# Tile 1's input projection among tile 0's chunk steps, and sample states multiplied one by one through six buffers

## The chip, the cores and the metric

One Trainium2 chip, eight cores, the same program on each. A core takes one prompt sequence and 16 of the 128 samples; the cores do not talk to each other. The metric is the device time in microseconds of the slowest core. TensorE is PE in the profile, VectorE DVE, ScalarE ACT, GpSimd POOL, and SyncE SP; SPq and POOLq are the sequencers that issue DMAs.

## What is computed

One step of a two-layer decoder on a prompt (2048 tokens plus 16 meta tokens, width 1024) and on samples (8 new tokens each, with states). Layer 0 mixes by a gated delta rule, layer 1 by windowed means; each is followed by a gated feed-forward layer with a short convolution. The mixer of layer 0, on which the change works, is cut down here:

```python
proj = jnp.einsum('bld,de->ble', h, w_in)              # q, k, v, gate z, two logits a head
qkv_c = silu(causal_dwconv(conv_prev, qkv, conv_w))    # four taps
q, k = l2norm(q) * DK ** -0.5, l2norm(k)
beta, g = sigmoid(b_logit), -exp(A_log) * softplus(a_logit + dt_bias)
G = cumsum(g)                                          # in a chunk
T = inverse(eye + strict(beta * (k k^T) * decay))
U, W = T (v * beta), T (k * beta * exp(G))
v_new = U - W S                                        # S: state of the head, 128 x 128
o = (q exp(G)) S + ((q k^T) * decay) v_new
S = S * exp(G_last) + (k exp(G_last - G))^T v_new
out = (rmsnorm(o) * silu(z)) w_out
```

For a sample, S is the state handed in (`state_gdn_rec`, eight heads of 128 x 128 float32, 512 KB a sample), and it is handed back updated.

## The kernel before

The tokens of a core are six tiles (`TILES`): 272, four times 384, and 256 prompt tokens with the 128 sample tokens. The activations of a tile stand channel by token in one of three buffers `xT`, its normed copy in one of three `U`, so tile k uses number k % 3.

A tile goes through stages: load and input projection P (32 output tiles of 128 channels, eight matmuls each), chunk steps, output projection O, feed-forward up and down (U0, D0), mixer of layer 1 (M), feed-forward again (U1, D1). The program runs for each tile k stage A (O, U0, D0 of tile k), stage B (M of tile k beside P of tile k + 2) and stage C (U1, D1 of tile k). Each engine's program is written out by Python generators, and `weave` takes so many chunk steps of the next tile between the units of a stage: a unit has a weight (13 for an up tile, 14 for a projection slot, 18 for a down tile), and steps are dealt out evenly by weight. `parts` says over which stages a tile's chunk steps go: tile 1's over stage A of tile 0; tile j's over C of tile j - 2 and A of j - 1; the last tile's also over B and C of j - 1. Tile 0's chunk steps are woven only into the 31 slots of tile 1's load (`LOAD_SLOTS`). Then comes the projection of tile 1 by itself, and `*_decay(1, 2)` and `(1, 3)`.

A chunk step is one product of a job in `chunk_schedule`. A job is 128 tokens (16 for the meta tokens, or the 128 sample tokens). Its A steps build T: decay matrices (g, d), transposes (k, v), products (kq, kk), and for seven levels (four for 16 tokens, three for 8-token samples) y, b and t, each in two halves of four heads. Each product takes a PSUM bank from a ring (`c_take`: banks 4 and 5 for A steps, 6 and 7 for state steps) and must wait until the reader named by `reader_of` has emptied it: VectorE for y, kq, kk, k and v, ScalarE for g, d, li, b, t and w. The B steps update the state and write the output. Operations of an engine run in the order in which they are written.

The sample job's B steps (`B_S`) are: c0 to c15, at which GpSimd issues the load of one sample's state with a cast to bfloat16 into one of sixteen buffers `SS16` (L2197); eight idle steps; u0 to u3, each for two heads, in which PE multiplies all sixteen states; then transposes and sixteen state updates s, for which SP loads float32 states again into six buffers `SS32` (L2242) and stores them (L2235). u0 waits for all sixteen loads:

```python
pe.wait_ge(S["rec16"], 15)
for hh in range(2):
    for s in range(16):
        i = mm(p[:, :, hh, 8 * s:8 * s + 8], lhsT=b["SS16"][s][:, h, :], rhs=v["WQ"][...], start=False, stop=(s == 15))
```

Weights are 97 pieces that go through seven slots `WS`. At first use a piece is loaded from float32 by GpSimd (a casting DMA, L712) and, for pieces other than P, written back to `w16` by SP in the tile that `kept_in` names (L730); later uses load bfloat16 on SP's queue (L743). The P pieces are read as float32 in tile 0 and for the first six of tile 1, and GpSimd converts all sixteen from memory to memory during tile 0's chunk steps (`pool_convert`, L720); SP's loads of P wait for the last conversion.

Lines in the rows: L788 load transposes, L851 norm sums, L857 to L859 norm factor, L965 projection matmuls, L1003 last tap on ScalarE, L1049 the other taps on VectorE, L994 Silu of q, k, v, L1008 Silu of z, L1101 to L1126 decay steps on PE, L1302 up tiles, L1332 and L1353 their last tap and Silu, L1422 down tiles, L1718 output tiles, L1921 y, L1934 b and t, L1940 w, L2022 ScalarE's copies of chunk products, L2115 VectorE's masked copies, L1982 and L1986 the steps u0 to u3.

Of the kernel before, what the change touches and what calls it, by code (L numbers as in the profile page):

```python
# [53 lines left out]
class Banks:  # L54
# [17 lines left out]
    def of(self, *key):  # L72
# [26 lines left out]
            + ["wl%d" % i for i in range(NW)] + ["wp%d" % i for i in range(NW)] + ["ws%d" % i for i in range(NW)] + ["cw"] + ["rec16"]  # L99
# [93 lines left out]
def kept_in(p):  # L193

    return 0 if p < 16 else p % 3
# [42 lines left out]
B_S = (["c%d" % s for s in range(16)] + ["i%d" % s for s in range(8)] + ["u0", "u1", "u2", "u3", "vt", "vx", "oT0", "oT1", "ot0", "ot1"]  # L238
# [4 lines left out]
def chunk_schedule(jobs):  # L243
# [4 lines left out]
    for j in range(n):  # L248
        late = [("B", j - 1, s) for s in B_OUT] if j else []
        for i, s in enumerate(a_steps(lev(j))):  # L250
            out.append(("A", j, s))
            if i >= 1 and late:
                out.append(late.pop(0))
        if jobs[j][0] == "P":
            out += [("B", j, s) for s in B_STATE]
# [49 lines left out]
class Program:  # L305
# [58 lines left out]
    def layout(self):  # L364
# [38 lines left out]
        b["QKVZ"] = A([128, 32, TW], BF16)  # L403
        self.within(r_small)
# [32 lines left out]
        self.within(r_h)  # L437
        b["hn"] = A([128, 8, 15 + TW], F32)
# [20 lines left out]
        self.within(r_a)  # L459
        b["SS16"] = [A([128, 8, 128], BF16) for _ in range(11)]  # L460
        self.within(r_qkvz)
        b["SS16"] += [A([128, 8, 128], BF16) for _ in range(5)]
# [4 lines left out]
        b["SS32"] = [spare[:, i * 1024:(i + 1) * 1024].rearrange("p (h v) -> p h v", v=128) for i in range(3)]  # L467
        self.within(r_a)
        b["vnx"] = A([128, 8, 4, 128], BF16)
        b["SS32"] += [A([128, 8, 128], F32) for _ in range(3)]  # L470
# [20 lines left out]
        self.sched = [chunk_schedule(j) for j in self.jobs]  # L491

# [39 lines left out]
    def woven(self, k, stage, main, side):  # L532

        for j in range(1, NTL):
            for pos, (kk, s, steps) in enumerate(self.parts(j)):
                if (kk, s) == (k, stage):
                    weave(main, side[j], self.TOTAL[stage], steps, 13 * (DECAY_T + 1) if pos == 0 and j > 1 else 0, 30)
                    return
# [3 lines left out]
    def tensor(self, e):  # L542
# [11 lines left out]
        weave((self.pe_load(pe, 1, s) for s in range(LOAD_SLOTS)), side[0], LOAD_SLOTS, len(self.sched[0]), 0, 0)  # L554
        for _ in self.pe_proj(pe, 1, None):
            pass
        self.pe_decay(pe, 1, 2)
        self.pe_decay(pe, 1, 3)
# [7 lines left out]
    def scalar(self, e):  # L566
# [11 lines left out]
        weave((self.act_load(act, 1, s) for s in range(LOAD_SLOTS)), side[0], LOAD_SLOTS, len(self.sched[0]), 0, 0)  # L578
        for _ in self.act_proj(act, 1, None):
            pass  # L580
        self.act_decay(act, 1, 2)
        self.act_decay(act, 1, 3)
# [7 lines left out]
    def vector(self, e):  # L590
# [16 lines left out]
        weave((self.dve_load(dve, 1, s) for s in range(LOAD_SLOTS)), side[0], LOAD_SLOTS, len(self.sched[0]), 0, 0)  # L607
        for _ in self.dve_proj(dve, 1, None):
            pass
        self.dve_decay(dve, 1, 2)  # L610
# [9 lines left out]
    def gpsimd(self, e):  # L620
# [19 lines left out]
        weave((self.pool_load(pool, 1, s) for s in range(LOAD_SLOTS)), side[0], LOAD_SLOTS, len(self.sched[0]), 0, 0)  # L640
        for _ in self.pool_proj(pool, 1, None):
            pass
        self.pool_decay(pool, 1)
# [52 lines left out]
    def in_f32(self, n):  # L696
        k, stage, i = self.order[n]
        return k == 0 or i < NW - 1 and k == 1 if stage == "P" else k <= kept_in(W_BASE[stage] + i)

    def kept(self, n):  # L700
        k, stage, i = self.order[n]
        return stage != "P" and k == kept_in(W_BASE[stage] + i)
# [19 lines left out]
    def sp_weight(self, sp, n):  # L722
# [13 lines left out]
        if stage == "P":  # L736
            sp.wait_ge(S["cw"], W_BASE["M"])
        else:
            home = self.place[kept_in(p), stage, i]
            sp.wait_ge(S["ws%d" % (home % NW)], home)  # L740
# [28 lines left out]
    def sp_rows(self, sp, k):  # L769
        S, stg = self.S, self.b["stg"]  # L770
        if 1 <= k <= 2:
            sp.wait_ge(S["tr"], k - 1, "L", 7)
# [95 lines left out]
    def pool_halo(self, pool, k, sg):  # L868
        S, H = self.S, HALO[sg]
        if k:  # L870
            pool.wait_ge(S["xh"], k - 1, sg)
        if sg != "P":
# [1442 lines left out]
```

## Time and profile before

| | us |
|---|---|
| runs shown | 2396.11, 2398.94, 2574.8 |
| median of them | 2398.94 |
| profiled execution | 2394.06 |
| its span, slowest core | 2392.5 |
| spans of the eight cores | 2373.6 to 2392.5 |
| PE busy | 1964.9 (82%) |
| VectorE busy | 1608.7 (67%) |
| ScalarE busy | 1191.9 (50%) |
| GpSimd busy | 886.6 (37%) |

The two shorter runs are 2.8 us apart. The profile is of the slowest core. Busy time of PE counts matmuls whose ends are modelled, and those at the low clock count double, so a stage is read with its granted clock (PEclk, as a share of 2.4 GHz) beside it. Times in the views run from the start of the span. A wait is given with what ended it; "issue" is time in which an engine waited for nothing that the profile shows.

### The profile page before, as it was taken

The page shows a single profiled execution, that of the slowest core. Times are in us where ns is not written, and L with a number is a line of the kernel's source. Part 1 is how long each engine was busy: PE and PEld are TensorE (multiplying, and loading weights), DVE is VectorE, ACT ScalarE, POOL GpSimd, SP SyncE. Part 2 cuts the span into 40 slices and gives each one's busy share as a digit, 9 for nine tenths or more (in the row PEclk, how much of TensorE's full clock was granted, in tenths as well). Part 3 has the DMA queues.
Part 4 walks back from the last instruction along what each step waited for, and adds up shares of the span by engine and source line. Part 5 has one row for each costly group of instructions (what it writes and reads, how often), then busy time and mean ns, then how long its engine had stood idle before and what let it go on. Part 6 is the DMA issues. An engine that isn't in the chain of part 4 may idle for free.

```text
span 2392.5 us, 47901 instructions; the slowest of 8 cores (2373.6 to 2392.5 us)
## 1 busy us (share of the span) xinstructions
PE 1964.9 (82%) x15242; PEld 1265.0 (53%) x15242; DVE 1608.7 (67%) x3084; ACT 1191.9 (50%) x2198; POOL 886.6 (37%) x1044
## 2 busy tenths in 40 slices
PE   6667777687888978988879998888999658898598
PEld 4444455545655645665545665545656334565265
DVE  5456666487557697667688577687586647484784
ACT  3345467346447447557357467347556133252152
POOL 4221333254424354423354323443232735322421
PEclk9677889989899999999999999999999689899598
DMA  9972766739997847886756743524544689846143
GB/s 186 132 90 80 159 112 114 156 101 175 177 216 160 202 129 154 181 221 162 195 141 178 187 161 114 160 98 143 159 153 148 131 153 255 269 139 183 37 136 124
DMA packets 153610, 369.08 MB, mean 154 GB/s; under 512 B 29026, under 2 KB 62818, under 8 KB 152801
## 3 DMA queue, kind: packets, MB, share of 16 engines
q1 hardware_dynamic: 109688, 267.34, 35.2%
q0 software_dynamic: 43680, 98.68, 28.1%
q8 instruction: 132, 2.16, 0.4%
q14 instruction: 110, 0.90, 0.2%
HBM read 406.90 MB, written 66.64 MB: 198 GB/s over the span
## 4 chain that ended last, share of the span: by engine, by line
PE 53%; DVE 17%; issue 11%; ACT 7%; DMA 5%; POOL 3%; SPq 2%; DVEq 0%; ACTq 0%; POOLq 0%
PE pb L1302 22%; PE pb L1422 12%; DVE arena L1049 7%; PE pb L1934 3%; DMA WS<-wts 2%; PE pb L1718 2%; PE pb L1311 2%; DVE U L865 2%; PE pb L1921 2%; ACT arena L2022 2%; PE pb L965 1%; PE pb L851 1%; DMA w<-WS 1%; SPq L743 1%; DVE arena L1565 1%
## 5 line engine op out<-in xcount | busy, mean ns | idle before, releaser
L1049 DVE SCALAR_TENSOR_TENSOR arena<-pb,vecs_sb,arena 128x384 f32<-128x384 f32 (+2 forms) x1488 | 819.6, 571 | 195.7 <-ACT arena L1332 111.5
L1302 PE MATMUL pb<-U,WS 128*128 128x386 bf16 (+1 forms) x4224 | 770.7, 327 | 42.8 <-DVE arena L1049 15.1
L1302 PEld LDWEIGHTS pb<-U,WS 128*128 128x128 bf16 x4224 | 400.6, 100 | 281.5 <-issue 75.4
L1332 ACT ACTIVATE arena<-pb,vecs_sb 128x384 f32<-128x384 f32 (+1 forms) x528 | 344.6, 656 | 349.4 <-PE pb L1302 312.4
L1403 POOL TENSOR_TENSOR arena<-arena 128x384 bf16<-128x384 f32 (+1 forms) x264 | 253.2, 960 | 483.8 <-ACT arena L1353 436.3
L1422 PE MATMUL pb<-arena,WS 128*128 128x384 bf16 (+1 forms) x2112 | 360.2, 322 | 17.5 <-DVE arena L1049 7.7
L2022 ACT ACTIVATE arena<-pb 128x512 bf16<-128x512 f32 (+1 forms) x461 | 257.0, 581 | 219.4 <-PE pb L1934 148.9
L965 PE MATMUL pb<-U,WS 128*128 128x387 bf16 (+3 forms) x1536 | 276.9, 334 | 46.7 <-DVE arena L1049 23.7
L1422 PEld LDWEIGHTS pb<-arena,WS 128*128 128x128 bf16 x2112 | 204.7, 99 | 131.1 <-issue 21.9
L2115 DVE TENSOR_TENSOR arena<-pb,msk 128x512 bf16<-128x512 f32 (+1 forms) x238 | 155.4, 670 | 127.6 <-PE pb L1921 127.1
L712 POOL DMA_DIRECT2D WS<-wts x182 | 105.0, 578 | 359.2 <-PE pb L1302 102.6
L965 PEld LDWEIGHTS pb<-U,WS 128*128 128x128 bf16 x1536 | 150.5, 101 | 161.4 <-issue 82.7
L837 POOL TENSOR_TENSOR sqF<-xT 128x384 bf16<-128x384 f32 (+1 forms) x120 | 99.1, 826 | 317.4 <-DVE xT L1452 185.5
L845 ACT ACTIVATE sqF<-xT 128x384 bf16<-128x384 f32 (+1 forms) x120 | 60.7, 506 | 285.5 <-DVE xT L1452 149.1
L1452 DVE TENSOR_TENSOR xT<-pb,xT 128x384 f32<-128x384 f32 (+1 forms) x96 | 51.6, 538 | 180.7 <-PE pb L1422 180.3
L1934 PE MATMUL pb<-arena 128*128 128x128 bf16 (+1 forms) x1472 | 139.3, 228 | 32.2 <-DVE arena L2115 15.9
L1934 PEld LDWEIGHTS pb<-arena 128*128 128x128 bf16 (+1 forms) x1472 | 104.8, 101 | 75.3 <-issue 53.1
L1353 ACT ACTIVATE arena<-arena 128x384 f32<-128x384 f32 (+1 forms) x264 | 131.7, 499 | 8.5 <-DVE arena L1049 6.7
L1525 POOL TENSOR_TENSOR arena<-arena 128x398 f32<-128x398 f32 (+8 forms) x120 | 101.4, 853 | 71.3 <-DVE U L1607 29.6
L994 ACT ACTIVATE arena<-arena 128x384 bf16<-128x384 f32 (+1 forms) x144 | 72.1, 505 | 83.0 <-DVE arena L1049 66.6
L1003 ACT ACTIVATE arena<-pb,vecs_sb 128x384 f32<-128x384 f32 (+1 forms) x144 | 80.3, 558 | 43.0 <-PE pb L965 42.1
L1921 PE MATMUL pb<-arena 128*128 128x128 bf16 (+1 forms) x808 | 76.7, 225 | 29.2 <-ACT arena L2022 19.3
(210 smaller groups left out, 2407.8 us busy)
## 6 DMA issues: line engine op xcount, KB each, us to landing
WS<-w SPq DMA_DIRECT2D x264, 512.0 KB, 4.3
WS<-wts POOLq DMA_DIRECT2D x120, 512.0 KB, 8.7
WS<-w SPq DMA_DIRECT2D x130, 352.0 KB, 4.0
w<-WS SPq DMA_DIRECT2D x48, 512.0 KB, 6.7
WS<-wts POOLq DMA_DIRECT2D x62, 352.0 KB, 6.2
w<-WS SPq DMA_DIRECT2D x32, 352.0 KB, 5.9
w<-wts POOLq DMA_DIRECT2D x17, 512.0 KB, 17.0
arena<-xp SPq DMA_DIRECT2D x15, 512.0 KB, 9.5
```

Of the source, the lines that this page charges most:

```text
L712: pool.e.dma_start(out=self.WS[:, n % NW, 0:c], in_=self.wts[W_BASE[stage] + i, :, 0:c]).then_inc(*self.S["wp%d" % (n % NW)].mark(n))
L965: i = pe.e.matmul(out, lhsT=w[:, kc, c0:c0 + 128], rhs=xn[:, kc, o:n + 3], start=(kc == 0), stop=(kc == 7))
L1049: i = dve.e.scalar_tensor_tensor(out=out[:, off:off + m], in0=pb[:, off + tap:off + tap + m], scalar=w, in1=out[:, off:off + m], op0=ALU.m ...
L1302: ins = pe.e.matmul(pb[:, 0:n + 2], lhsT=w[:, ab, kc, :], rhs=xn[:, kc, 0:n + 2], start=(kc == 0), stop=(kc == 7))
L1332: act.e.activation(out=b["t0"][s % 6][:, 0:n], in_=self.ring.of(k, sg, "up", s)[:, 2:2 + n], func=AF.Identity, bias=self.vcol(fcb, fc), sc ...
L1353: act.e.activation(out=b["sa"][i % 3][:, 0:n], in_=b["t0"][2 * i % 6][:, 0:n], func=AF.Silu).then_inc(*S["silu"].mark(k, sg, i))
L1403: pool.e.tensor_tensor(out=b["hT"][:, i, 0:n], in0=b["sa"][i % 3][:, 0:n], in1=b["t0"][(2 * i + 1) % 6][:, 0:n], op=ALU.mult).then_inc(*S[ ...
L1422: ins = pe.e.matmul(pb[:, 0:n], lhsT=w[:, j, :], rhs=b["hT"][:, i, 0:n], start=(i == 0), stop=(i == 21))
L1921: i = mm(p[0:L, sl(hh)], lhsT=v["LI"][0:L, sl(h)], rhs=idb if lev == 1 else B[0:L, sl(h)], start=True, stop=True)
L1934: i = mm(p[0:L, sl(hh)], lhsT=a[0:L, sl(h)], rhs=c[0:L, sl(h)], start=True, stop=True)
L2022: cp = lambda out, in_, sc=1.0: act.e.activation(out=out, in_=in_, func=AF.Copy, scale=sc)
L2115: tt(out=h3(out[0:L, cs], L), in0=h3(P()[0:L, 0:4 * L], L), in1=m, op=ALU.mult).then_inc(*mark(k, "A", j, "-" + name))
```

## The change

Two things are changed.

In the head, tile 0's chunk steps are dealt out over the load and the input projection of tile 1 together (31 + 448 units of weight, in place of 31). For that tile 0's q, k, v and z get a place of their own (`QKVZ0`, in `xT[2]` and `U[2]`, unused until tile 2), the projection's tiles use banks 0 to 3, and tile 1's squares stand in `sq1`. Tile 1's decay steps move behind output tiles 0, 4 and 7 of tile 0, and tile 1's chunk steps start only behind the eighth. The P pieces are read as float32 in tiles 0 and 1, and are written back in tile 1; the sixteen conversions go, the one of M stays. SP's load of tile 2's rows waits for tile 1's sums of squares.

In the tail, `SS16` has six buffers, in `xT[0]`, which tile 3 has left. c0 to c5 stand ahead of the sample job's A steps. Steps U0 to U15 multiply one sample's state by eight heads each, and c6 to c15 stand between them, each behind a wait for the product that last used the buffer. u0 to u3 only read the banks. SP's step for the prompt's state and the first three `SS32` loads is at U0, the next three behind U15.


```diff
-    return 0 if p < 16 else p % 3
+    return 1 if p < 16 else p % 3

+NSC = 6
-B_S = (["c%d" % s for s in range(16)] + ["i%d" % s for s in range(8)] + ["u0", "u1", "u2", "u3", "vt", ...
+B_S = ([x for s in range(16) for x in ("U%d" % s, "c%d" % (s + NSC))[:2 if s + NSC < 16 else 1]] + ["u0", "u1", "u2", "u3", "vt", ...

+        if jobs[j][0] == "S":
+            out += [("B", j, "c%d" % s) for s in range(NSC)]

+        b["QKVZ0"] = (x2[:, 0:22 * n0]..., self.Uf[2][:, 0:10 * n0]...)
+        b["sq1"] = A([128, 16, TW], BF16)
-        b["SS16"] = [A([128, 8, 128], BF16) for _ in range(11)]   (+ 5 in the QKVZ region)
+        b["SS16"] = [spare.bitcast(BF16)[...] for i in range(NSC)]
+        b["SS32"] = [A(...) for _ in range(3)] + [spare[...] for i in range(3)]

-                    weave(main, side[j], self.TOTAL[stage], steps, 13 * (DECAY_T + 1) if pos == 0 and j > 1 else 0, 30)
+                    weave(main, side[j], self.TOTAL[stage], steps, (13 * (DECAY_T + 1) if j > 1 else 8 * self.W_O) if pos == 0 else 0, 30)

-        weave((self.pe_load(pe, 1, s) for s in range(LOAD_SLOTS)), side[0], LOAD_SLOTS, len(self.sched[0]), 0, 0)
-        for _ in self.pe_proj(pe, 1, None):
-            pass
-        self.pe_decay(pe, 1, 2)
-        self.pe_decay(pe, 1, 3)
+        first = itertools.chain((self.pe_load(pe, 1, s) for s in range(LOAD_SLOTS)), self.pe_proj(pe, 1, None))
+        weave(first, side[0], LOAD_SLOTS + self.W_MIX, len(self.sched[0]), 0, 0)

-        return k == 0 or i < NW - 1 and k == 1 if stage == "P" else k <= kept_in(W_BASE[stage] + i)
+        return k <= kept_in(W_BASE[stage] + i)
-        return stage != "P" and k == kept_in(W_BASE[stage] + i)
+        return k == kept_in(W_BASE[stage] + i)

     sp_rows:
+        elif k == 2:
+            sp.wait_ge(S["zpe"], 1, "ss")
     pe_proj:
+            ring = R_UP if k == 1 else R_P
     pe_pre (act_pre, dve_pre, pool_pre with their own output tiles):
+            if k == 0 and dc in (0, 4, 7):
+                self.pe_decay(pe, 1, (0, 4, 7).index(dc) + 1)

     pe_chunk, sample job:
+            elif name[0] == "U":
+                s = int(name[1:])
+                if s == 0: ... the four banks are taken, V times T is multiplied into them
+                pe.wait_ge(S["rc%d" % (s % NSC)], s)
+                for h in range(8):
+                    i = mm(p[:, :, h % 2, 8 * s:8 * s + 8], lhsT=b["SS16"][s % NSC][:, h, :], rhs=..., start=False, stop=(s == 15))
     pool_chunk:
-            if k == 0 and step % 7 == 6 and step // 7 < 17:
-                self.pool_convert(pool, (list(range(16)) + [W_BASE["M"]])[step // 7])
+            if k == 0 and step == 6:
+                self.pool_convert(pool, W_BASE["M"])
+                if s >= NSC:
+                    pool.wait_ge(S["cpe"], k, "B", j, "U%d" % (s - NSC))
     sp_chunk:
-            if part == "B" and name == "c0":
+            if part == "B" and name == "U0":
```

## Rows read from the trace of the kernel before

**Rows 1.** the profile's page, first line: span and range of cores

```profile
span 2392.5 us, 47901 instructions; the slowest of 8 cores (2373.6 to 2392.5 us)
```

**Rows 2.** windows: stretch, length, busy us (instructions) by engine, PEclk, DMA share, GB/s

```profile
82.00:211.00 129.00, 85.10 (x766) 58.84 (x765) 62.81 (x93) 50.91 (x107) 31.83 (x34) 0.63 0.62 78
211.00:258.00 47.00, 45.64 (x323) 26.42 (x321) 39.62 (x66) 26.91 (x52) 16.53 (x22) 0.95 0.68 173
...
270.00:475.00 205.00, 149.93 (x1437) 116.67 (x1437) 116.87 (x212) 112.14 (x207) 71.73 (x87) 0.92 0.66 127
1867.00:1906.00 39.00, 17.15 (x92) 8.14 (x89) 25.32 (x32) 10.06 (x19) 35.03 (x40) 0.55 0.45 98
```

**Rows 3.** chain of waits, one stretch in tile 0, one in tile 4: start, us, what

```profile
305.06 0.94 PE pb L1302 x8
...
1951.60 1.34 PE pb L1302 x8
```

**Rows 4.** timeline of PE, 76 to 170 us: start, us, operation, [idle before]

```profile
123.51 0.38 PE L1921 MATMUL pb<-arena 128*128 128x128 bf16 x4 [0.55 <-DVE arena L2115]
...
127.39 0.88 PE L1921 MATMUL pb<-arena 128*128 128x128 bf16 x8 [0.35 <-ACT arena L2022]
...
140.53 1.07 PE L1921 MATMUL pb<-arena 128*128 128x128 bf16 x8 [0.35 <-ACT arena L2022]
...
144.91 1.18 PE L1921 MATMUL pb<-arena 128*128 128x128 bf16 x8 [0.24 <-ACT arena L2022]
```

**Rows 5.** timeline of PE, 165 to 320 us

```profile
255.00 0.75 PE L1101 MATMUL pb<-wba_sb,U 128*128 128x16 bf16 x24
...
270.29 0.40 PE L1126 MATMUL pb<-idb,arena 128*72 128x128 bf16 x2 [4.79 <-POOL arena L1168]
...
295.81 3.25 PE L1302 MATMUL pb<-U,WS 128*128 128x274 bf16 x8
```

**Rows 6.** groups of instructions, 165 to 271 us: count, busy, mean ns, idle before

```profile
L1049 DVE SCALAR_TENSOR_TENSOR arena<-pb,vecs_sb,arena 128x384 f32<-128x384 f32 x72 | 42.7, 615 | 8.2 <-ACT arena L1003 2.9 <-DVE arena L1049 0.5
...
L1003 ACT ACTIVATE arena<-pb,vecs_sb 128x384 f32<-128x384 f32 x24 | 13.8, 575 | 11.3 <-PE pb L965 11.0
...
L994 ACT ACTIVATE arena<-arena 128x384 bf16<-128x384 f32 x24 | 12.4, 520 | 10.2 <-DVE arena L1049 10.1
```

**Rows 7.** groups of ScalarE alone, 270 to 475 us

```profile
L2022 ACT ACTIVATE arena<-pb 128x512 bf16<-128x512 f32 x81 | 45.8, 596 | 40.7 <-PE pb L1934 26.5 <-PE pb L1908 12.7 <-PE pb L1940 0.7
...
L1353 ACT ACT_TABLE_LOAD x6 | 7.7, 1283 | 0.1
...
L2042 ACT ACT_TABLE_LOAD x4 | 5.1, 1283 | 0.1
```

**Rows 8.** groups of PE alone, 270 to 475 us

```profile
L851 PE MATMUL pb<-sqF,ones_m 128*128 128x272 bf16 (+1 forms) x23 | 5.6, 301 | 0.8 <-DVE arena L2115 0.8
L788 PE MATMUL pb<-cst,arena 128*128 128x128 f32 x24 | 4.9, 321 | 0.0
```

**Rows 9.** timeline of PE around the state loads, 1862 to 2000 us

```profile
1906.39 14.26 PE L1302 MATMUL pb<-U,WS 128*128 128x386 bf16 x64 [2.07 <-DVE U L865]
1944.13 0.37 PE L1982 MATMUL pb<-arena 128*128 128x128 bf16 x2 [23.49 <-DMA arena<-st_rec]
```

**Rows 10.** timeline of POOL in the same stretch

```profile
1893.29 0.97 POOL L2197 DMA_DIRECT2D arena<-st_rec  x1
...
1903.30 6.15 POOL L2197 DMA_DIRECT2D arena<-st_rec  x7
1939.76 0.88 POOL L2197 DMA_DIRECT2D arena<-st_rec  x1 [30.30 <-issue]
```

**Rows 11.** DMA view, 1890 to 1945 us: queue: packets, MB, share; issues

```profile
q0 software_dynamic: 16640, 4.20, 84.4%
...
arena<-st_rec POOLq DMA_DIRECT2D x16, 256.0 KB, 18.1
```

**Rows 12.** windows behind the state loads, columns as in rows 2

```profile
1980.00:2000.00 20.00, 17.33 (x115) 9.33 (x116) 19.13 (x34) 11.89 (x20) 11.29 (x9) 1.00 0.80 215
```

## What the change does to the time: the prediction

> **What bounds the kernel now.** I read the page first, then busy time by stage, then the chain of waits and the timelines of the stages that the diff touches. The span is 2392.5 us [rows 1], the profiled execution 2394.1 us, so 1.6 us lie outside the span. The runs shown have a median of 2398.9 us (2396.1 lowest), 0.2% above the profiled one. Two stretches matter.
>
> The first is the head. Tile 0's chunk steps run nearly alone from 82 to 211 us, tile 1's input projection alone from 211 to 258, the last decay steps to 270, and then comes stage A of tile 0 with tile 1's chunk steps woven in, to 475 [rows 2]. In the 129 us of chunk steps PE is busy 85 us, but at a granted clock of 0.63. The projection's 47 us hold 45.6 us of PE at 0.95 and 39.6 us of VectorE. What ends the waits in a chunk step is a reader of its PSUM bank: only banks 4 and 5 serve the A steps, so each product waits until ScalarE (0.60 us a copy) or VectorE has emptied the bank of the product two steps ago. A level of the triangular inverse, six steps, takes 127.39 - 123.51 = 3.9 us at the high clock and 144.91 - 140.53 = 4.4 us at the low one [rows 4], so 0.65 to 0.73 us a step.
>
> The second is the tail. The stretch 1867 to 1906 has PE busy 17 of 39 us and POOL 35 of 39 [rows 2]. Then PE does eight U tiles (64 matmuls) and sits idle 23.5 us until 1944.1, for the sample states [rows 9]. Their sixteen loads begin at 1893.3; POOL cannot issue the last one before 1939.8, having stood 30.3 us on it [rows 10].
>
> **Head: the woven stage.** It has 171 chunk steps (38 for the 16-token job, 61 for each full one, 11 at the end) over 31 load slots and 32 projection tiles, so 11 steps in the load and five to a tile. No row shows such a mix; the nearest is stage A of tile 0, where tile 1's 189 chunk steps are woven into up and down tiles. Its 205 us are two parts. Main work on PE at the high clock: an up tile is 0.94 us for 8 matmuls [rows 3], 0.1175 each, so 44 up tiles 41.4, 176 down matmuls 20.7, 64 output matmuls 7.5, the load's 24 transposes 4.9, 23 norm matmuls at the same 0.12 2.8 [rows 8]: 77.3 us. The rest, 127.7 us, is 0.677 us for each of 189 steps: next to nothing overlaps, though PE, VectorE and ScalarE are busy only 73%, 57% and 55% [rows 2].
>
> With that rate: load 8 us, 32 tiles at 1.34 (a tile of 386 columns, [rows 3]) 42.9, 133 full steps at 0.677 90.0. The small job's 38 steps I put at 0.5 (its matmuls have 16 columns): 19. Sum 160. One thing is worse than in stage A: the three taps of a projection tile are queued on VectorE in the same slot, behind ScalarE's last tap (0.58 us), and take 3 x 0.62 = 1.85 us [rows 6]; the up tiles' taps are one slot late and find their input ready. A chunk product read by VectorE right behind a tile waits for them. Going through six slots by hand (six positions of a level's D D A A A A against five steps a slot) gives slots of 5.8, 5.4, 4.7, 4.5, 4.5 and 5.8 us, mean 5.1, against 1.34 + 5 x 0.65 = 4.6: 0.5 to 0.6 more for each of 24 tiles, 13 us. The woven stage is then 174 us, against 129 + 47 = 176 before: **2 us less**. Bounds: from below 148, if the reader queues fill each other's gaps (taps free, 0.58 us a step); from above 194, if taps and table loads are fully exposed. Near stage A's row, which has the same readers, I stay at 174.
>
> ScalarE switches function tables in such a mix: stage A has 12 loads of 1.28 us, ten of them in [rows 7]; the chunk steps alone had hardly any. The woven stage would have about 171/189 x 12 = 11. The rate of 0.677 already carries stage A's.
> The Trainium skill ("ScalarE: Activation LUTs", section "Table sets: the hidden batching unit") says to batch calls by table set, all of one set before the other. It speaks against this weave, which puts Silu between Exp calls; by it the separate stages are the better order.
>
> **Head: weights.** The sixteen conversions leave POOL and the DMA queue; instead all 16 pieces of tile 1 are loaded as float32 and written back. A piece is needed each two tiles, about 10 us; its 1 MB read and 0.5 MB write-back have seven slots of lead. I cost it at nothing: the 176 us it replaces had DMA shares of 0.62 and 0.68 [rows 2]. Without that cover a piece costs PE some 3 us. The load of tile 2's rows now waits on SP for tile 1's sums of squares, and SP's write-backs stand behind it; they are due 17 us later.
>
> **Head: decay and output projection.** Before, tile 1's decay steps ran from 255.0 to 270.3, 12 us of them exposed, and the first up tile began at 295.8 [rows 5], 37.8 us behind the projection; by then 25 chunk steps were done (131/1011 of 189). Now the decay chain runs beside eight output tiles: 0.9 for the first, 15.3 - 2.8 = 12.5 for the chain, 4 to 5 for the norm, so 18 us to the first up tile, in which only 6 chunk steps run. The other 19 come later at 0.677: 12.9. So 18 + 12.9 = 31 against 37.8. I take **5 us less** (0 to 8), since the chain meets other readers.
>
> **Tail.** Six loads now go out ahead of the sample job's A steps, some 60 us earlier, into tile 3's finished x tile. The other ten each wait for the product that frees the buffer, U0 to U9. U0 stands at slot 13 to 14 of the mix stage, where the first load stood before, about 1893 us. The matmuls are the same 128 small ones. So ten loads instead of sixteen lie behind 1893. The software queue held 84.4% of 16 engines for 55 us [rows 11], 2.9 us a load; from first issue to PE's release it was 50.8 / 16 = 3.2. Ten make 32 us: the last lands at 1925, and U15 follows. In the order of PE, U15 stands behind about seven up tiles, which it would reach at 1906 + 12 = 1918 (7 x 1.34 and six products of 0.3), so the load decides: 1944 - 1925 = **19 us less**. Bounds: at best the loads are hidden and POOL has three issues fewer (2.7 us) ahead of the norm: 26. At worst refills come in rounds of the 18.1 us that a load took to land [rows 11]: 1893 + 18 + 18 + 6 = 1935, 9 us less. What is late next is stage C, with the DMA engines at a share of 1.05 [rows 12]; the bytes behind 1944 are unchanged and the stage starts earlier, so I let the gain pass.
>
> Sum: 2394.1 - 2 - 5 - 19 = **2368 us**.
>
> **Rivals.** (1) Forecast, 2368, own range 2350 to 2384: 0.55. (2) Reader queues exposed: 11 table loads of 1.28 are 14 us and the taps 6 more, woven stage 194, total 2388: 0.17. For it: ScalarE's copies stand on the chain; against: stage A has the same loads. The page of ScalarE named above is the rule behind it. (3) The wait for states only moves, to U6 and on, since POOL may not run ahead of PE: no tail gain, 2387: 0.08. (4) Overlap: woven stage 148, total 2342: 0.10. For it: VectorE is busy only 102 of the 176 us [rows 2]; against: stage A's rate. (5) The low clock stays: the chunk steps had 0.63 with PE idle in short waits, and if the woven stage is granted 1.2 GHz each tile costs 1.34 more, 43 us, total 2411: **slower**: 0.10. It decides from a woven stage of 200 us, where it has eaten the other 24 us. Against: stage A had 0.92.
> The Trainium skill ("TensorE: Matmul & The Clock Gate", section "Loop structure matters more than you think") says that matmuls kept back to back stay at the fast clock and a wait between them makes it drop; the granted 0.63 agrees, and the new projection tiles would be what keeps it up.
>
> **How the numbers follow.** About 2% (48 us, below 2351 or above 2447) is what a measurement of this kernel can tell from no change. Rival 4 and a corner of the forecast are below: faster 0.12. Above 2447 only the low clock with late weights on top: 0.03. Within: 0.85. Rivals 1, 2 and 3 hold 0.80, so the range is 2348 to 2396.
>
> **What would show it.** Woven stage from 82 to about 256 us with a granted clock near 0.9; slots of about 5 us; ScalarE with some 11 more table loads there; first up tile of tile 0 about 18 us behind it, stage A ending near 468. PE's wait for st_rec of a few us, spread over U6 to U15, none of 23 us, and no 30 us stand on POOL. Wrong if the clock stays near 0.6, if a slot takes 4 or 6 us, or if stage C gives the tail's gain back on SP's queue.

## The result and the profile after

The changed kernel takes 2435.45 us (median of 4 runs, 2428.65 to 2438.61) against 2397.53 for the kernel before: a ratio of 1.0156, 95% interval 1.0131 to 1.018, so 38 us slower. (The ratios and the medians of the experiments below leave out runs that fell in the chip's slower state; without its one such run the kernel before has 2396.11.) The forecast was 2368, its range 2348 to 2396. The sign was wrong. The profiled execution has

```profile
span 2432.2 us, 47971 instructions; the slowest of 8 cores (2408.1 to 2432.2 us)
```

against [rows 1]. The views below are those of core 4, the core that the rows of before come from; its span is 2423.7 us. Source lines past 260 of the changed kernel stand a little lower than before: L970 is the projection's matmul (L965), L1008 ScalarE's tap (L1003), L1054 VectorE's taps (L1049), L1946 and L1933 products of the chunk steps (L1934, L1921), L2127 the masked copies (L2115), L1307 the up tiles (L1302).

First the stage windows, as in [rows 2]: the woven stage up to the first output tile, the output projection and the norm, and the rest of stage A of tile 0.

```profile
82.00:303.00 221.00, 136.21 (x1023) 85.07 (x1024) 102.07 (x166) 91.39 (x174) 46.61 (x52) 0.74 0.38 84
303.00:332.00 29.00, 18.58 (x185) 14.29 (x186) 7.55 (x20) 7.56 (x20) 8.95 (x20) 0.68 0.74 165
332.00:530.00 198.00, 137.03 (x1338) 106.55 (x1336) 115.83 (x202) 107.49 (x196) 64.34 (x75) 0.91 0.60 118
```

The output projection began at 270.5 before and begins at 303.0 now: 32.5 us are lost in the woven stage, though PE is busy only 136 of 221 us, and the granted clock is 0.74. The same stretch of the kernel before:

```profile
82.00:270.50 188.50, 133.58 (x1100) 87.14 (x1099) 108.03 (x175) 85.27 (x175) 50.38 (x67) 0.72 0.65 110
```

PE was busy 133.6 us at a mean clock of 0.72, so against the kernel before the clock is not what was lost: PE's busy time grew by 2.6 us, its idle time by 29.9 (54.9 to 84.8). The clock counts only against the forecast, which hoped for 0.9. Stage A up to the mix stage took 207.5 us (270.5 to 478.0) and takes 227.4: another 20. At the output projection of tile 4 the core is 59.4 us late (7 of them from the stages between). The tail then gives 25.6 back on this core (9.2 on core 0, the slowest).

One slot of the woven stage, first on PE:

```profile
179.33 1.50 PE L970 MATMUL pb<-U,WS 128*128 128x387 bf16 x8
...
184.41 1.01 PE L1946 MATMUL pb<-arena 128*128 128x128 bf16 x8 [3.14 <-DVE arena L2127]
...
186.22 2.79 PE L970 MATMUL pb<-U,WS 128*128 128x387 bf16 x8
188.80 1.06 PE L1933 MATMUL pb<-arena 128*128 128x128 bf16 x8
192.60 0.38 PE L1946 MATMUL pb<-arena 128*128 128x128 bf16 x4 [2.73 <-DVE arena L2127]
```

the same microseconds on VectorE:

```profile
189.79 2.06 DVE L1054 SCALAR_TENSOR_TENSOR arena<-pb,vecs_sb,arena 128x384 f32<-128x384 f32 x3 [5.52 <-ACT arena L1008]
191.77 1.28 DVE L2127 TENSOR_TENSOR arena<-pb,msk 128x512 bf16<-128x512 f32 x2
```

and on ScalarE:

```profile
189.11 0.58 ACT L1008 ACTIVATE arena<-pb,vecs_sb 128x384 f32<-128x384 f32 x1 [1.99 <-PE pb L970]
```

Read them together. PE ends the tile at 189.0. ScalarE's tap runs to 189.7; VectorE has stood 5.5 us for it, does its three taps until 191.8, and only then the masked copies of the chunk product that PE finished at 189.9. PE stands 2.7 us. The tile ahead of the stand of 3.14 us took 1.50 us, the one behind it 2.79: the two levels of the clock. The whole woven stage on PE, where waits end, in us in total, times, longest:

```profile
PE pb L1946 <- DVE arena L2127: 19.6, 15, 3.1
...
PE pb L1933 <- DVE arena L2127: 8.2, 3, 3.1
...
PE pb L1975 <- DVE S L2135: 6.1, 2, 3.1
```

The same products, L1934 and L1921 there, had almost nothing of this before:

```profile
PE pb L1934 <- DVE arena L2115: 4.8, 13, 0.5
...
PE pb L1921 <- DVE arena L2115: 1.6, 5, 0.6
```

On VectorE:

```profile
DVE arena L1054 <- ACT arena L1008: 70.2, 24, 5.5
```

VectorE stands 70 us in 24 places for ScalarE's tap, with copies queued behind that PE needs. In the stages alone the same taps had 2.9 us of such idle time [rows 6].

The tail, on PE, answers to [rows 9]:

```profile
1963.63 0.34 PE L1998 MATMUL pb<-arena,xT 128*128 128x16 bf16 x8 [1.56 <-DMA xT<-st_rec]
1967.72 0.36 PE L1998 MATMUL pb<-arena,xT 128*128 128x16 bf16 x8 [3.74 <-DMA xT<-st_rec]
1969.50 0.36 PE L1998 MATMUL pb<-arena,xT 128*128 128x16 bf16 x8 [1.42 <-DMA xT<-st_rec]
```

The stand of 23.5 us is gone; three of 1.4 to 3.7 us are left.

### The profile page after: what moved, and what is told of

The parts are those of the page before. It is cut to its first block, busy times and chain, and to the rows that moved or that the text cites. A ratio compares the mean times of both kernels' runs of the same rounds, so it can differ in the third digit from the quotient of the medians.

```text
span 2432.2 us, 47971 instructions; the slowest of 8 cores (2408.1 to 2432.2 us)
## 1 busy us (share of the span) xinstructions
PE 1969.5 (81%) x15242; PEld 1263.1 (52%) x15242; DVE 1604.4 (66%) x3084; ACT 1201.8 (49%) x2206; POOL 885.8 (36%) x1038
## 4 chain that ended last, share of the span: by engine, by line
PE 54%; DVE 17%; issue 10%; ACT 8%; DMA 7%; POOL 3%; SPq 0%; DVEq 0%; ACTq 0%; POOLq 0%
PE pb L1307 22%; PE pb L1427 12%; DVE arena L1054 7%; PE pb L970 3%; PE pb L1946 3%; DMA WS<-wts 2%; DVE U L867 2%; PE pb L1725 2%; PE pb L1316 2%; PE pb L1933 2%; DMA w<-WS 2%; ACT arena L2034 1%; PE pb L853 1%; DMA xT<-st_rec 1%; DVE arena L1570 1%
## 5 line engine op out<-in xcount | busy, mean ns | idle before, releaser
L1054 DVE SCALAR_TENSOR_TENSOR arena<-pb,vecs_sb,arena 128x384 f32<-128x384 f32 (+2 forms) x1488 | 821.6, 572 | 243.8 <-ACT arena L1337 94.1
L1307 PE MATMUL pb<-U,WS 128*128 128x386 bf16 (+1 forms) x4224 | 769.6, 327 | 44.3 <-DVE arena L1054 16.4
L1307 PEld LDWEIGHTS pb<-U,WS 128*128 128x128 bf16 x4224 | 399.6, 100 | 281.2 <-issue 78.7
L970 PE MATMUL pb<-U,WS 128*128 128x387 bf16 (+3 forms) x1536 | 300.9, 350 | 41.6 <-DVE arena L1054 26.0
L715 POOL DMA_DIRECT2D WS<-wts x192 | 110.9, 579 | 497.9 <-PE pb L970 181.5
L970 PEld LDWEIGHTS pb<-U,WS 128*128 128x128 bf16 x1536 | 155.3, 105 | 161.9 <-issue 92.2
L2127 DVE TENSOR_TENSOR arena<-pb,msk 128x512 bf16<-128x512 f32 (+1 forms) x238 | 154.9, 670 | 121.0 <-PE pb L1933 120.7
L1946 PE MATMUL pb<-arena 128*128 128x128 bf16 (+1 forms) x1472 | 136.3, 225 | 56.8 <-DVE arena L2127 31.5
L1946 PEld LDWEIGHTS pb<-arena 128*128 128x128 bf16 (+1 forms) x1472 | 103.9, 100 | 99.9 <-issue 78.4
L1008 ACT ACTIVATE arena<-pb,vecs_sb 128x384 f32<-128x384 f32 (+1 forms) x144 | 80.5, 559 | 81.0 <-PE pb L970 80.3
L1933 PE MATMUL pb<-arena 128*128 128x128 bf16 (+1 forms) x808 | 74.4, 222 | 34.2 <-ACT arena L2034 19.0
L999 ACT ACTIVATE arena<-arena 128x384 bf16<-128x384 f32 x120 | 61.9, 520 | 62.0 <-DVE arena L1054 49.1
```

The costliest lines, as they stand in the source:

```text
L715: pool.e.dma_start(out=self.WS[:, n % NW, 0:c], in_=self.wts[W_BASE[stage] + i, :, 0:c]).then_inc(*self.S["wp%d" % (n % NW)].mark(n))
L970: i = pe.e.matmul(out, lhsT=w[:, kc, c0:c0 + 128], rhs=xn[:, kc, o:n + 3], start=(kc == 0), stop=(kc == 7))
L1054: i = dve.e.scalar_tensor_tensor(out=out[:, off:off + m], in0=pb[:, off + tap:off + tap + m], scalar=w, in1=out[:, off:off + m], op0=ALU.m ...
L1307: ins = pe.e.matmul(pb[:, 0:n + 2], lhsT=w[:, ab, kc, :], rhs=xn[:, kc, 0:n + 2], start=(kc == 0), stop=(kc == 7))
L1933: i = mm(p[0:L, sl(hh)], lhsT=v["LI"][0:L, sl(h)], rhs=idb if lev == 1 else B[0:L, sl(h)], start=True, stop=True)
L1946: i = mm(p[0:L, sl(hh)], lhsT=a[0:L, sl(h)], rhs=c[0:L, sl(h)], start=True, stop=True)
```

## The experiments

All times are medians, with the interval of the ratio to the kernel before, which has 2390.5 to 2392.5 us in these comparisons. The kernels ran on three chips, and the changed kernel itself was measured beside a kernel before of 2396.1 us, so a difference between two comparisons is safer by the ratios than by the medians.

| kernel | us | ratio, 95% interval |
|---|---|---|
| tail part alone | 2374.8 | 0.9926 (0.9903 to 0.9949) |
| the same again | 2373.3 | 0.9922 (0.9897 to 0.9946) |
| head part alone | 2445.8 | 1.0218 (1.0194 to 1.0241) |
| late taps | 2393.8 | 1.0006 (0.9989 to 1.0022) |
| projection not woven | 2405.0 | 1.0055 (1.0035 to 1.0075) |
| two taps left out | 2398.9 | 1.0020 (1.0003 to 1.0036) |
| tiles multiplied twice | 2464.3 | 1.0287 (1.0225 to 1.0349) |
| late taps, decay steps back | 2382.3 | 0.9959 (0.9921 to 0.9997) |
| late taps, rows behind | 2385.9 | 0.9973 (0.9938 to 1.0009) |
| the same again | 2388.7 | 0.9989 (0.9955 to 1.0024) |
| tail part and float32 weights | 2384.0 | 0.9962 (0.9916 to 1.0007) |

**The two halves.** The kernel before with the edits to `B_S`, `chunk_schedule`, the state buffers and the U steps; and the changed kernel with just these undone. The core of it:

```
+NSC = 6
-                    pe.wait_ge(S["rec16"], 15)
+                pe.wait_ge(S["rc%d" % (s % NSC)], s)
```

> The kernel before with the tail part alone: the sample states through six buffers, U0 to U15. If the tail part gains what the forecast gave it (bounds 9 to 26 us, 25 us read on core 4 and 9 on core 0 of the changed kernel), the time is 2372 to 2390 us against 2397.5 before, with 2379 the middle. If stage C gives the gain back, or the wait only moves to U6 and on, it is 2395 to 2400.

> The changed kernel with the tail part undone: sixteen state loads, one wait. If head and tail add up, it is the changed kernel's 2435.5 plus the tail's gain: 2445 to 2460 us, 48 to 62 us slower than before. If the lost time comes from the buffers that the tail part uses, it is under 2430.

The tail part gains 17.6 us, the head part loses 53.3; together 36, where 38 were measured. The two add up, and the tail's gain is not given back in stage C.

**The order on VectorE.** In `dve_proj`:

```
         if real and fc < 24:        # before it, one line new:
+            fc = (PFC[idx - 1] if idx else 24) if k == 1 else fc
```

> The changed kernel, but VectorE does the three taps of a tile of tile 1's input projection one slot later, so they find ScalarE's tap ready and the chunk's masked copies in the slot of the tile no longer stand behind a wait of VectorE for ScalarE. Theory A (the order on VectorE holds PE up, and the low clock follows from PE's waits): PE's waits for the masked copies at L2127 fall from 2.7 to 3.1 us to under 1 us, slots go from 6.1 to about 5 us, the granted clock of the stretch from 82 us to the end of the woven stage rises from 0.74 to about 0.9, the time is 2390 to 2405 us. Theory B (the chunk steps are simply additive to the tiles, or float32 weights set the pace): woven stage stays at 220 us, time 2430 to 2440. Theory C (the taps' work on VectorE itself, wherever it stands): woven stage 205 to 220, time 2420 to 2435.

By moving three instructions of each tile one slot the kernel is 36 us shorter than the changed kernel by the ratios (1.0156 to 1.0006), 42 by the medians, and no different from the kernel before. The same waits of PE in this kernel (each source line one further down):

```profile
PE pb L1947 <- DVE arena L2128: 8.9, 15, 1.7
...
PE pb L1976 <- DVE S L2136: 3.2, 2, 1.7
PE pb L1934 <- DVE arena L2128: 3.0, 4, 1.7
```

They sum to 15.1 us against 33.9: 18.8 less. The groups of PE in the woven stage, of the changed kernel:

```profile
L970 PE MATMUL pb<-U,WS 128*128 128x387 bf16 (+1 forms) x256 | 70.1, 438 | 0.3 <-DVE U L867 0.2
...
L1946 PE MATMUL pb<-arena 128*128 128x128 bf16 (+1 forms) x216 | 22.0, 241 | 25.4 <-DVE arena L2127 19.6 <-ACT arena L2034 5.5
```

and with late taps:

```profile
L970 PE MATMUL pb<-U,WS 128*128 128x387 bf16 (+1 forms) x256 | 58.8, 382 | 0.3 <-DVE U L867 0.2
...
L1947 PE MATMUL pb<-arena 128*128 128x128 bf16 (+1 forms) x216 | 18.3, 213 | 16.4 <-DVE arena L2128 8.9 <-ACT arena L2035 7.4
```

The same matmuls take 11.3 and 3.7 us less (and the other products' group, L1933, 11.9 before and 10.2 now, 1.7 less): 16.7 us from the clock. Waits and clock are 35.5 of the 37.7 us by which the output projection begins sooner (303.0 to 265.3). B and C fall. Of theory A the order on VectorE is shown, and the time lies in its range (2390 to 2405); the longest waits are 1.7 us and not under 1, and the clock is 0.81 over the stage, not 0.9. VectorE's own wait for ScalarE's tap falls from 70.2 us to 0.7. Whether the clock rose because these stands went is less sure: the next two kernels bear on it.

**The length of the queue.** In `dve_proj`, in the old order:

```
                 for tap in (2, 1, 0):
+                    if k == 1 and tap < 2:
+                        S["cv"].table[k, "P", fc, tap] = S["cv"].n
+                        continue
```

> The changed kernel (2435.5 us), with two of the three VectorE taps of each projection tile of tile 1 left out (taps 1 and 0 of the convolution of tile 1 are not computed), in their old place ahead of the chunk's masked copies. What stands between ScalarE's tap and the masked copy is then 0.62 us instead of 1.85. If that queue is the cause by its length, PE's waits for the masked copies fall from about 3.1 to 1.8 us, the clock rises with them, and the woven stage is 195 to 205 us instead of 220: 2405 to 2420. If the cause is that VectorE stands for ScalarE's tap at all, whatever follows it, the stage stays over 210: 2422 to 2435.

This kernel leaves out two taps of each tile, so its outputs are not those of the reference; it serves for the time alone. PE's longest wait for the copies is 1.7 us, as worked out, and the stage on core 4 is 195 us (82 to 276.9). The time is 2398.9, below the range of 2405 to 2420: 48 taps less are 33 us of kernel time by the ratios and 36 by the medians, so 0.68 to 0.76 us a tap against the 0.62 that it runs. PE's waits in the three groups are 18.1 us (11.2, 3.7 and 3.2), close to the 15.1 of late taps, but the clock is 0.77 and PE is busy 130.4 us against 119.5 there. So the clock does not simply follow these waits.

**Is the clock a cause of its own?** In `pe_proj`, behind the eight matmuls of a tile:

```
+                for kc in range(8 if k == 1 else 0):
+                    i = pe.e.matmul(out, lhsT=w[:, kc, c0:c0 + 128], rhs=xn[:, kc, o:n + 3], start=(kc == 0), stop=(kc == 7))
```

> The changed kernel (2435.5 us), but each projection tile of tile 1 is multiplied twice into the same bank: 256 more matmuls, 43 us of PE at 2.4 GHz, 86 us at 1.2 GHz. Theory A1 (PE's idle time in the slots drops the clock, and the low clock is half of the loss): the granted clock of the woven stage rises from 0.74 to 0.9 and more, a slot's second pass costs 1.34 us but its first one is 0.6 to 1.3 us shorter, the stage grows by 10 to 30 us: 2445 to 2465. Theory A2 (the clock has nothing to do with how busy PE is here, only the order on VectorE counts): the clock stays near 0.74 and the stage grows by 55 to 86 us: 2490 to 2520.

The groups of PE of the first and of the second pass:

```profile
L970 PE MATMUL pb<-U,WS 128*128 128x387 bf16 (+1 forms) x256 | 65.9, 416 | 0.2 <-DVE U L867 0.2
L972 PE MATMUL pb<-U,WS 128*128 128x387 bf16 (+1 forms) x256 | 57.5, 375 | 0.0
```

PE's waits for VectorE stay (20.9, 8.4 and 6.1 us against 19.6, 8.2 and 6.1), yet the granted clock of the stage rises from 0.74 to 0.83 and the first pass is 4.2 us shorter. The output projection begins 40.5 us later on core 4; the kernel is 29 us longer. The time is at the upper end of A1's range; the stage's growth lies between the two theories, the clock stays short of A1's 0.9, and the first pass gains 0.13 us a tile where A1 had 0.6 and more. So the mean clock of the stage rose when PE had more to do with the stands still there, but the work that was there before got little of it. What share of the loss is the clock's own stays open; adding work to PE is no remedy here, taking the stands away is.

**What of the loss is not the weave.** The projection behind the chunk steps again, all else of the head part kept:

```
-        first = itertools.chain((self.pe_load(pe, 1, s) for s in range(LOAD_SLOTS)), self.pe_proj(pe, 1, None))
-        weave(first, side[0], LOAD_SLOTS + self.W_MIX, len(self.sched[0]), 0, 0)
+        weave((self.pe_load(pe, 1, s) for s in range(LOAD_SLOTS)), side[0], LOAD_SLOTS, len(self.sched[0]), 0, 0)
+        for _ in self.pe_proj(pe, 1, None):
+            pass
```

> The changed kernel, but tile 1's input projection stands alone behind tile 0's chunk steps as before; float32 weights for tile 1, the decay steps within stage O, the thinner first stretch of stage A and the tail part are kept. If the weave alone costs the time, the chunk steps and the projection take 176 us again, and the time is 2375 to 2395 us. If float32 weights or the moved decay and norm cost it, the projection takes over 60 us instead of 47 or stage A stays longer by 20 us and more, and the time is 2405 to 2435.

It is 30 us over the tail part alone: the head's other edits cost time too. Of the two cases that were expected it is the second, at its lower edge: the projection takes 51 us (211.8 to 263.1), and stage A up to the mix stage 234 (265.3 to 499.3) against 207.5 before. Here the first up tile stands 36.2 us behind the first output tile (25.3 before). POOL, timeline:

```profile
268.12 0.53 POOL L719 DMA_DIRECT2D WS<-wts  x1 [4.00 <-DMA w<-WS]
273.40 1.06 POOL L719 DMA_DIRECT2D WS<-wts  x2 [4.75 <-DMA w<-WS]
...
294.09 0.59 POOL L719 DMA_DIRECT2D WS<-wts  x1 [13.81 <-DMA w<-WS]
294.70 1.24 POOL L843 TENSOR_TENSOR sqF<-xT 128x272 bf16<-128x272 f32 x2
```

POOL stands on the write-back of a weight slot, and the squares of the norm, for which PE and with it the up tiles wait, are queued behind. The next three kernels take this apart. On top of the tail part alone, the weights:

```
 def kept_in(p):
-    return 0 if p < 16 else p % 3
+    return 1 if p < 16 else p % 3
```

> The kernel before with the tail part (2374.8 us), plus tile 1's projection weights read as float32 and written back, without the sixteen conversions; nothing woven, decay steps where they were. The forecast costs this edit at nothing inside a woven stage. Here the 16 pieces have only the 47 us of the projection: if the seven slots of lead cover them, 2373 to 2378; if the transfers or POOL's order hold PE up, 2380 to 2390, with the projection over 50 us.

Float32 weights alone: the projection's last tile ends at 263.6 instead of 258.1 and the time is 2384.0 against 2374.8, with three runs near 2379 and three near 2389. So the edit costs some 4 to 15 us where the projection stands alone, 5 of them in it; the intervals of the two ratios overlap, and only the 5 us in the trace are plain.

The two others start from late taps. In `sync`, the load of tile 2's rows moves from ahead of stage O's weights to behind them:

```
-            if k + 2 < NTL:
+            if 0 < k and k + 2 < NTL:
                 self.sp_rows(sp, k + 2)
 ...
+            if k == 0 and dc == 7:      # in sp_pre
+                self.sp_rows(sp, 2)
```

> Late taps (2394.1 us), but SP issues the load of tile 2's rows behind the output projection's weights instead of ahead of them. In late taps SP stands on tile 1's sums of squares until 269.3 us, its three write-backs of output weights go out from 271.4, and POOL waits 5.7 us for one of them with the norm's squares queued behind. If that order is the cause, POOL's wait goes, the first up tile begins 5 to 7 us sooner and the time is 2386 to 2390. If the write-backs themselves or the weights of the output projection are late anyway, nothing changes: 2393 to 2395.

> The woven head with late taps and tile 2's rows behind the output weights, once more, beside the tail part alone. If the woven head is worth anything when mended, it is under tail_again by 3 us and more; the traces (stage A of tile 0 218 us instead of 204, weights in float32) say 5 to 10 us over it: 2378 to 2386.

POOL in the changed kernel, and then with late taps and the rows behind:

```profile
315.66 0.34 POOL L1173 CAST arena<-arena 128x24 bf16<-128x24 f32 x2
324.48 0.59 POOL L715 DMA_DIRECT2D WS<-wts  x1 [8.47 <-DMA w<-WS]
```

```profile
273.34 0.34 POOL L1174 CAST arena<-arena 128x24 bf16<-128x24 f32 x2
273.95 0.59 POOL L715 DMA_DIRECT2D WS<-wts  x1 [0.27 <-issue]
```

The stand is gone, and from the first output tile to the first up tile it is 20.4 us (260.6 to 281.0) against 26.8 with late taps and 28.9 in the changed kernel. In time it is 7.9 us less than late taps the first time and 5.0 the second, but the intervals of the ratios overlap with that of late taps, so the stand's end is shown by the trace and its worth in kernel time is not. Beside the tail part alone on the same chip it is 15 us more, where 5 to 10 were expected: even mended, the woven head gains nothing and costs some.

Last, on top of late taps, tile 1's decay steps behind the woven stage, with no lead (so on all engines; PE here):

```
+        self.pe_decay(pe, 1, 1)
+        self.pe_decay(pe, 1, 2)
+        self.pe_decay(pe, 1, 3)
         for k in range(NTL):
 ...
-            if k == 0 and dc in (0, 4, 7):
-                self.pe_decay(pe, 1, (0, 4, 7).index(dc) + 1)
```

> Late taps (2394.1 us) plus tile 1's decay steps back in their old place, behind the woven stage, and no lead for tile 1's chunk steps in stage A. Late taps has a woven stage as short as forecast (266 us on core 4) but its stage A of tile 0 takes 225 us instead of 207.5, where the forecast had a gain of 5 in the two. If the moved decay chain, with the 8 output tiles of lead that it brings, is what lengthens stage A, that stage is back at 207 to 210 us, the chain in front costs about 10 us, and the time is 2380 to 2388 us. If stage A is long for another reason (float32 weights, or the woven stage leaving work behind), it stays at 220 us and over and the time is 2398 to 2408.

Stage A of tile 0 is back at 206.5 us (274.3 to 480.8), the chain in front costs 10.0 (18.5 from the last projection tile to the first output tile, 8.5 with late taps, 8.9 in the changed kernel), and the time is 2382.3, in the range expected if the moved decay chain, with its lead of eight output tiles, is what lengthens stage A. From the last projection tile to the mix stage it is 8.9 us shorter than late taps (225.0 against 233.9). The kernel changes the chain and the lead together, so it does not say which of them costs.

> The tail part alone once more, on the same chip as the next one: 2370 to 2380 us, 15 to 20 us less than before.

It repeated: 18.2 us less than before. This is the version to keep: both times the whole interval of its ratio lies below 1, at 0.5% to 1% less.

## Why the forecast was wrong, point by point

- **Tail, 19 us less: right.** 17.6 and 18.2 measured alone. On core 4 of that kernel the last state product comes at 1920.7, where the forecast had the last load landing at 1925; the core was already 6.3 us early at tile 4's output projection, so 17 of the 23.4 us by which PE is released sooner are the change's. The waits came mostly at U6 to U8, one load at a time, not spread to U15. In the changed kernel the gain read on single cores was 9 to 26.
- **Woven stage, 2 us less: wrong, and the step that failed is the slot's sum.** The forecast went through the slots and gave the taps 0.5 to 0.6 us a tile, 13 in all, for a mean slot of 5.1. The 32 slots from 100.6 to 294.1 have a mean of 6.0, the 6 us that the prediction itself had named as a sign of being wrong. The queue was seen and named; it was sized as work added to the slot. What it is, is an order: ScalarE's tap and three taps stand between PE's tile and the copy that PE's next product needs, and PE waits for such a copy 20 times, up to 3.1 us each, 34 us in all where the separate stages had some 7. Taking that order away (late taps) ends the last tile 37.3 us sooner, so the term of 13 was a third of what it had to be. Late taps' last tile ends at 256.8, where the forecast had 256, but that is luck: the forecast needed its 13 us of exposed taps to get there, and without them its sum is 160 us, while late taps takes 174.8 to the last tile and 183.3 to the first output tile. So the rest of the sum was 15 to 23 us too small as well; a clock of 0.81 where about 0.9 was forecast is part of that, how much no run separates. (The sum also adds up to 173, not 174.)
- **The upper bound of 194 and the rival of the low clock were kept apart; in this stage the two came together.** Rival 2 priced exposed taps at 6 us and the clock at nothing; rival 5 wanted 1.2 GHz throughout and priced it at 43, against 0.92 in stage A. With late taps both went together, 18.8 us of waits and 16.7 of PE's busy time. But the stands are not all that lowers the clock: the chunk steps alone had 0.63 with waits for these copies of at most 0.6 us. Table loads, the other half of rival 2, were 11 as forecast, and 11 with late taps too: they are not what those 36 us were, and what they cost otherwise was not tried. The Trainium skill ("ScalarE: Activation LUTs", section "Table sets: the hidden batching unit") says to do all calls of one table set before the next. It pointed to the right sign, but the runs do not show it as the cause: with as many table loads late taps are 36 us faster by the ratios.
- **The clock.** The Trainium skill ("TensorE: Matmul & The Clock Gate", section "Loop structure matters more than you think") has the clock fall where matmuls stand behind long DMA waits. The trace agrees for a wait on VectorE: 1.50 us for a tile ahead of the stand of 3.14 us, 2.79 behind it. What the forecast added, that the projection tiles would keep the clock up in this mix, failed: 0.74, and 0.81 even with late taps.
- **Decay and output projection, 5 us less: wrong.** From the last projection tile to the first up tile the forecast had 18 us; it is 37.8 (294.1 to 331.9), and was 36.2 before (the last tile ended at 259.6; the forecast's 37.8 counts from 258). 8.9 us are the last chunk steps, which the sum had placed within the woven stage but which end behind its last tile; 8.5 are POOL's stand on a write-back. The other 20.4 are the chain, forecast as 18. The stretch behind, first up tile to mix stage, grew from 182.2 to 198.5 us, 16.3 where the 19 displaced steps were priced at 12.9. With the decay steps back in their place the two together are 8.9 us shorter: the move that was to gain 5 costs.
- **Float32 weights at nothing: right in the woven stage, wrong behind it.** No wait for a piece of tile 1 is among PE's large waits there. The prediction named the queue (SP's write-backs behind tile 2's rows) and called them due 17 us later; the first was needed at once, by POOL, with the norm's squares behind it.
- **Rivals and the sum.** No rival held by itself. Rival 5's 2411 had the sign and part of the mechanism, and its turning point, a woven stage of 200 us, was passed at 212 (82 to 294.1); it had 0.10. The miss is 67 us (2435 against 2368). On core 4 it is 57: 38 are the woven stage (last tile at 294 instead of 256), 20 the way to the first up tile (37.8 instead of 18), 3 the stretch behind it and 7 the stages up to tile 4's output projection, less 9 by which the tail and the end of the program came out better than forecast, and 2 that the rounding to 258 takes back. The remaining 10 are mostly the core: core 4 was the slowest before, and now core 0 is, 8.5 us behind it. The upper end of the range left out that such losses add.

## What to carry to other kernels

When two streams are woven, go through each reader's queue slot by slot and ask what stands ahead of the instruction that PE's next product needs, and what that one waits for in the same slot. An instruction whose input is made in its own slot belongs one slot later. A miss there costs the stand of the whole chain, not the length of the instruction, and here the clock fell with it: the same three taps a tile, one slot later, were worth 36 us by the ratios. And a measured end point that matches the forecast confirms only what the forecast still contains: compare term by term. And whenever a wait is put into a DMA queue, ask who waits for what stands behind it.

## What the runs showed that was not expected

- With PE busy 136 of 221 us and standing 11 times for 2.7 to 3.1 us for a VectorE copy, the granted clock was 0.74; doubling the projection's matmuls with the same stands gave only 0.83. The separate stages before had 0.72 over the same work (0.63 in the chunk steps, 0.95 in the projection), without such stands.
- In the kernels with the woven head two later up stages begin later than the projections ahead of them explain. With late taps, timeline of PE:

```profile
906.89 1.47 PE L970 MATMUL pb<-U,WS 128*128 128x384 bf16 x8 [1.42 <-DVE arena L1055]
915.62 4.63 PE L1308 MATMUL pb<-U,WS 128*128 128x386 bf16 x18 [7.26 <-ACT arena L1013]
```

Before, the wait ahead of this up stage was 4.5 us, for VectorE's taps. The changed rotation of the banks after tile 1's projection (four banks instead of five) would do this, but no run tried it; it stays open.
